# Four low-half buffers and five raw buffers in a two-layer encoder with experts

**Profiler page.** One profiled execution on the slowest core, in us unless ns is written; L12 is line 12 of the kernel. 1 busy time (PEld: TensorE's weight loads), 2 busy tenths in 40 slices (PEclk: granted clock), 3 DMA queues, 4 the chain that ended last, 5 costly groups with the idle time before them and its releaser, 6 DMA issues.

```text
span 1330.8 us, 17114 instructions
## 1 busy us (share of the span) xinstructions
PE 1273.2 (96%) x6193; PEld 1033.9 (78%) x6193; DVE 1138.2 (86%) x952; ACT 931.4 (70%) x752; POOL 92.1 (7%) x110
## 2 busy tenths in 40 slices
PE   7989999999999999999999999899999999999995
PEld 6977888888987777777877777777777787777774
DVE  5887644458988899998999999789999989999997
ACT  5555333345644788887888787778878887888873
POOL 1660000000830000000000000000000000000000
PEclk9999999999999999999999999999999999999998
DMA  9647555544452999999999999999999999999991
GB/s 319 221 140 242 190 185 186 186 148 155 160 189 79 386 376 367 393 398 406 409 409 407 378 409 394 408 373 392 397 378 405 398 409 409 408 393 397 397 407 75
DMA packets 133055, 425.20 MB, mean 320 GB/s; under 512 B 9009, under 2 KB 11345, under 8 KB 132961
## 3 DMA queue, kind: packets, MB, share of 16 engines
q1 hardware_dynamic: 131600, 420.21, 83.1%
q0 software_dynamic: 1216, 3.71, 1.0%
q10 hardware_dynamic: 144, 0.07, 0.0%
HBM read 422.91 MB, written 1.05 MB: 319 GB/s over the span
## 4 chain that ended last, share of the span: by engine, by line
PE 68%; DVE 16%; issue 9%; ACT 4%; SPq 1%; DMA 1%; DVEq 0%; ACTq 0%
PE bank L1815 18%; PE bank L1816 16%; PE bank L1817 16%; DVE w_lo L1197 8%; PE bank L2151 6%; PE bank L2152 5%; DVE w_lo L1219 2%; PE bank L2197 1%; DVE arena L1300 1%; ACT w_hi L844 1%; DMA raw<-in_w_in 1%; PE bank L2123 1%; ACT w_hi L824 1%; PE bank L2184 1%; PE bank L2108 1%
## 5 line engine op out<-in xcount | busy, mean ns | idle before, releaser
L1197 DVE TENSOR_TENSOR w_lo<-raw,w_hi 128x2048 fp32r<-128x2048 f32 x216 | 486.7, 2286 | 18.1 <-PE bank L1817 11.2
L824 ACT CAST w_hi<-raw 128x2048 fp32r<-128x2048 f32 x216 | 408.3, 1914 | 66.7 <-PE bank L1817 66.0
L1815 PE MATMUL bank<-w_hi,parts 128*128 128x512 f32 x824 | 332.4, 403 | 15.9 <-DVE w_lo L1197 5.9
L1816 PE MATMUL bank<-w_lo,parts 128*128 128x512 f32 x824 | 323.2, 392 | 0.0
L1817 PE MATMUL bank<-w_hi,parts 128*128 128x512 f32 x824 | 322.9, 392 | 0.0
L2151 PE MATMUL bank<-w_hi,parts 128*128 128x512 f32 x672 | 269.4, 401 | 7.7 <-ACT arena L1051 2.9
L2152 PE MATMUL bank<-w_lo,parts 128*128 128x512 f32 x672 | 263.5, 392 | 0.0
L1815 PEld LDWEIGHTS bank<-w_hi,parts 128*128 128x128 f32 x824 | 155.5, 189 | 68.3 <-issue 21.8
L1197 DVE TENSOR_TENSOR w_lo<-arena,w_hi 128x2048 fp32r<-128x2048 f32 x80 | 181.2, 2288 | 12.8 <-issue 5.3
L1219 DVE TENSOR_TENSOR w_lo<-raw,w_hi 128x2048 fp32r<-128x2048 f32 x60 | 138.6, 2311 | 60.0 <-PE bank L1817 45.5
L1817 PEld LDWEIGHTS bank<-w_hi,parts 128*128 128x128 f32 x824 | 155.4, 189 | 34.2
(11 more groups left out here) (263 smaller groups left out, 1270.3 us busy)
## 6 DMA issues: line engine op xcount, KB each, us to landing
raw<-in_wu_exp SPq DMA_DIRECT2D x79, 1024.0 KB, 9.2
raw<-in_wg_exp SPq DMA_DIRECT2D x73, 1024.0 KB, 7.9
raw<-in_wd_exp SPq DMA_DIRECT2D x64, 1024.0 KB, 10.0
arena<-in_wd_exp SPq DMA_DIRECT2D x32, 1024.0 KB, 10.4
arena<-in_wg_exp SPq DMA_DIRECT2D x26, 1024.0 KB, 10.2
arena<-in_wu_exp SPq DMA_DIRECT2D x22, 1024.0 KB, 8.4
raw<-in_w_in SPq DMA_DIRECT2D x20, 1024.0 KB, 5.8
tokens<-in_wd_exp SPq DMA_DIRECT2D x16, 1024.0 KB, 10.8
```

The costliest lines, as they stand in the source:

```text
L824: a.copy(to, ring[s]).then_inc(hi_ready, 1)
L1197: v.tensor_tensor(low(n), ring[s], high(n).bitcast(F32), ALU.subtract).then_inc(lo_ready, 1)
L1815: mm(psum, left[0], right[0], start=first, stop=False)
L1816: mm(psum, left[0], right[1], start=False, stop=False)
```

**Timings so far.**

| what | value |
|---|---|
| time, median of 3 runs | 1331.04 us (1327.87 to 1332.25) |
| the profiled execution: time, span | 1332.62 us, 1330.8 us |
| busy in the span | PE 1273.2 us, DVE 1138.2 us, ACT 931.4 us, POOL 92.1 us |
| from 480 to 700 us (experts) | PE 215.55 us, DVE 206.44 us, ACT 181.06 us of 220 us |
| the DMA engines there | 395 GB/s, share 1.02 |
| from 120 to 250 us (dense layer) | PE 130.00 us, DVE 70.15 us, ACT 57.74 us of 130 us |

**Computes.**

```python
def swiglu(x, wg, wu, wd):
    return (jax.nn.silu(x @ wg) * (x @ wu)) @ wd

def moe_swiglu(x, w_router, b_router, wg, wu, wd):
    logits = (x @ w_router).astype(jnp.float32) + b_router.astype(jnp.float32)
    top_v, top_i = lax.top_k(logits, TOP_K)
    top_w = jax.nn.softmax(top_v, axis=-1)
    combine = jnp.sum(jax.nn.one_hot(top_i, N_EXPERTS, dtype=jnp.float32) * top_w[..., None], axis=-2)
    out = jnp.zeros_like(x)
    for e in range(N_EXPERTS):
        out = out + combine[..., e:e + 1] * swiglu(x, wg[e], wu[e], wd[e])
    return out

def reference(x, ...):
    for l in range(DEPTH):
        mix = hybrid_mixer(x, w_in[l], ..., w_out[l])
        h = layer_norm(ALPHA * x + mix, ln1_g[l], ln1_b[l])
        if l % 2 == 0:
            f = swiglu(h, wg_dense[0], wu_dense[0], wd_dense[0])
        else:
            f = moe_swiglu(h, w_router[0], b_router[0], wg_exp[0], wu_exp[0], wd_exp[0])
        x = layer_norm(ALPHA * h + f, ln2_g[l], ln2_b[l])
    return x
```

**Modification.**

`w_lo` gets a fourth buffer (SPLIT = 4) and `raw` five in place of six (RAW = 5); both arrays are of 1 MB units, so the memory in use is the same. In the experts the ring has eight slots, and a pair's 84 units are laid out on them in seven rounds of eight and four of seven. DVE's subtractions run three units ahead (AHEAD = 3) where they ran two ahead: one more is made before mixer 0, and in the experts `subtract_expert(p, u + AHEAD)` names a unit further on. The index of the low buffer in the experts is now reckoned as that of the high one. In the norms the subtraction for the second row tile stands behind `tile` and `x_low` in place of ahead of them. The small parameters are still loaded behind the third weight unit (n == TT is n == 2). The load of the last norm's rows goes to the last slot of the ring, and its wait is worked out by the same formula, with the new ring.

```diff
--- before.py
+++ after.py
@@ -58,10 +58,10 @@
 
 
 UNIT = 2048
-RAW = 6
+RAW = 5
 
 HIGH = 4
-SPLIT = 3
+SPLIT = 4
 HI_AHEAD = HIGH - 1
 AHEAD = SPLIT - 1
 MIXER_KINDS = [(k, h) for k in "vqkpo" for h in range(2)] + [("w", h) for h in range(4)]
@@ -173,8 +173,8 @@
 IN_PAIR, IN_FIRST = Events(PAIR, False), Events(PAIR_FIRST, True)
 
 
-RING = 9
-SLOT = [s for n in (9, 9, 9, 9, 8, 8, 8, 8, 8, 8) for s in range(n)]
+RING = 8
+SLOT = [s for n in (8, 8, 8, 8, 8, 8, 8, 7, 7, 7, 7) for s in range(n)]
 assert len(SLOT) == PAIR_UNITS and PAIR_UNITS % SPLIT == 0 and PAIR_UNITS % HIGH == 0
 
 
@@ -291,8 +291,8 @@
 
         ln_old, ln_new = (shaped(arena[:, n:n + 2 * D], [2, D]) for n in (at[0] - 2 * D, 2048))
 
-        LAST_SLOT = 8
-        ln_last = shaped(raw[:, (MOE_UNIT0 + 4) % RAW, :], [2, D])
+        LAST_SLOT = RING - 1
+        ln_last = shaped(raw[:, (MOE_UNIT0 + RAW - 2) % RAW, :], [2, D])
         ln_mid = shaped(arena[:, ARENA - 2 * D:ARENA], [2, D])
         ln_rows = {1: ln_old, 2: ln_mid, 3: ln_new}
         rows = carve([4, T])
@@ -547,10 +547,9 @@
 
 
         assert at[0] <= ARENA - UNIT
-        assert (MOE_UNIT0 - LATE) % SPLIT == 0
-
-        ring = [raw[:, (MOE_UNIT0 + 5) % RAW, :], arena[:, ARENA - UNIT:], arena[:, 0:UNIT],
-                tokens[:].rearrange("p t d -> p (t d)")] + [raw[:, (MOE_UNIT0 + n) % RAW, :] for n in range(5)]
+
+        ring = [raw[:, (MOE_UNIT0 + RAW - 1) % RAW, :], arena[:, ARENA - UNIT:], arena[:, 0:UNIT],
+                tokens[:].rearrange("p t d -> p (t d)")] + [raw[:, (MOE_UNIT0 + n) % RAW, :] for n in range(RAW - 1)]
         assert len(ring) == RING and LAST_SLOT == RING - 1
 
         def uses(s):
@@ -585,7 +584,7 @@
             return w_hi[:, (MOE_UNIT0 - LATE + v) % HIGH, :]
 
         def low(v):
-            return w_lo[:, v % SPLIT, :]
+            return w_lo[:, (MOE_UNIT0 - LATE + v) % SPLIT, :]
 
         def halves(v, width):
 
@@ -613,7 +612,7 @@
                         sp.dma_start(gate_raw[:, l, :, :],
                                      w_in[l, :, GATE_COL:GATE_COL + 2 * HEADS].rearrange("(k p) h -> p k h", p=P)
                                      ).then_inc(gatew_in, 16)
-                if n == SPLIT - 1:
+                if n == TT:
                     sp.dma_start(cst[:, C_TRI:], consts[:, C_TRI:]).then_inc(consts_in, 16)
                     for (norm, gb), w in (((1, "g"), ln1_g), ((1, "b"), ln1_b), ((2, "g"), ln2_g), ((2, "b"), ln2_b)):
                         row = R_LN[(norm, gb)]
@@ -1474,11 +1473,13 @@
                     for n in range(2):
                         residual_half(s, t, n)
                     normalise(s, t)
-                    if s < 3 or t == 0:
+                    if t == 0:
                         ahead()
                     tile(s, t)
                     if s < 3:
                         x_low(s, t)
+                        if t:
+                            ahead()
                     else:
                         token_rows(s, t)
 
```

**Effect.** Run time went up by 1.3%.

| | before | changed |
|---|---|---|
| median | 1330.97 us (4 runs) | 1347.86 us (4 runs, 1344.74 to 1350.41) |
| ratio | | 1.0129 (95% interval 1.0099 to 1.0159) |
| span of the profiled execution | 1330.8 us | 1348.6 us |

A forecast was written before the change was run, and what follows sets the result against it. In the experts PE and DVE were taken to run at nearly the same pace, with the gain bounded by DVE's 11.6 us of waits for a low buffer. Sum: 1331 - 6 + 1 = 1326 us, range 1315 to 1337 us.

The forecast's parts named there:

- Ahead of the experts DVE's waits end 1.9 us later with a cast, mostly in stretches that PE bounds, and it comes to about nothing: Ahead of the experts, DVE's 45.5 us of waits for PE end 1.9 us later; the norms' move gives about as much back.
- The move of a subtraction in the norms gives some back: In two norms, one subtraction moved behind the tile gives back about as much as the later-ending waits cost.
- In the experts the gain is bounded by 11.6 us, and half of it, 6 us, is to be had: In the experts, DVE's 11.6 us of waits for a free low buffer bound the gain; about half, 6 us, was expected.
- The subtraction one place earlier delays the turns by 1 to 2 us: In the experts, hidden-row products and low halves come up to 2.3 us later; PE may wait 1 to 2 us.
- The loads reach as far as before: Weight loads lose one slot and gain one unit of DVE's lead, so their reach stays the same.
- The way to slower: DVE in lock step with ACT, some ten waits of a cast in the mixers and at the ends of expert blocks, 1341 us: In mixers and at expert blocks' ends, some ten 1.9 us waits for casts give 1341 us; any slower outcome had 0.20.

**Why the prediction was wrong.**

The prediction was 1326 us, 5 us faster; the kernel took 1347.86 us against 1330.97 us before.

The main cause: the subtraction of each unit was put three units ahead in the mixers, the dense layer and the norms too, as far ahead as ACT's cast of the same unit. There DVE and ACT wait for each other in turn: ACT's cast stands in its order behind SiLUs and exponentials that wait for DVE, and DVE's subtraction stands ahead of its next convolution and waits for that cast. Ahead of the experts DVE's waits for casts rose from 14.5 to 96.0 us, and the start of the experts moved from 424.6 to 453.3 us, 28.7 us. With the lead of three taken back ahead of the experts alone, all else of the change kept, the kernel took 1329.3 us; with the order of the norms taken back too, 1320.0 us. With that lead taken from mixer 1 on, in the norms' old order, it took 1333.4 us, and from the norm after the dense layer to the experts 12.6 us more than with the lead in the experts alone. With the lead kept everywhere and ACT's casts in the mixers moved ahead of that work, 1336.2 us: 11.6 us of the loss came back with DVE's program untouched. The rival cause, the raw buffer given away, falls: it alone, with nothing in return, took 1331.9 us.

Step by step:

- *Ahead of the experts DVE's waits end 1.9 us later with a cast, mostly in stretches that PE bounds, and it comes to about nothing.* This is the step that failed: 28.7 us (1.9 us of them at the very start, where kernels with one order of DVE's work differ by up to 4 us). The waits of DVE for PE (45.5 us) all lay in the dense layer, where PE is busy throughout, and that layer with the norm ahead of it did lose only 1.7 us (from +11.3 to +13.1 us, rounded). But the new waits don't stand where the old ones stood. A subtraction that had waited for nothing, or 0.18 us, now waits until ACT is through with its other work and one or two casts: 2.4, 2.4 and 4.2 to 4.4 us in each mixer, all on the chain between convolution, SiLU and attention. In mixer 0 the waits for casts came to 11.6 us in place of 2.3 us. The sum priced old waits and did not walk through ACT's order to find new ones.
- *PE's clock* was in no term. After a wait of 4.4 us the matmuls of 256 columns started 0.21 us apart instead of 0.12 us, at the lower of the two levels, for some 3 us; the granted clock from 60 to 140 us was 0.91 where it had been 1.00. What share of the 28.7 us this is was not separated. In one kernel with the old order there the clock fell behind the first norm as well, and norm and dense layer took 1.8 us more, so even the 1.7 us above may be the clock's.
- *The move of a subtraction in the norms gives some back.* It gave nothing back and cost. Made alone, with two units of lead ahead of the experts, it put that subtraction on PE's path and took the kernel from 1320.0 to 1329.3 us. In the changed kernel PE waits for no low half there, yet the norm after the dense layer lost 3.7 us: its first subtraction waits 1.65 us for a cast, and where the second one had stood DVE is idle for 2.05 us until PE has turned the rows.
- *In the experts the gain is bounded by 11.6 us, and half of it, 6 us, is to be had.* Right in direction, mis-sized: the gain was 10.9 us, 8.1 us of it in stretches that repeat from trace to trace. The reason given was wrong as well, and that the gain stayed under the bound is luck. The prediction held that the bound was DVE's waits for a free buffer, and that PE's longer waits for low halves came mostly from DVE being short of time, which no buffer mends. With the fourth buffer but no further lead those waits of DVE for PE are gone and nothing is gained (1333.7 us); the buffer does not mend PE's waits either (29.3 us in place of 29.4 us), but the lead does, with DVE as busy as before, so they were not a shortage of its time. It is the lead that counts: with it PE's weight loads waited 11.2 us for low halves in place of 29.4 us. That it helps by having a third unit ready when DVE turns to hidden rows and sums, which wait for PE, fits DVE's order but was not tried by itself.
- *The subtraction one place earlier delays the turns by 1 to 2 us.* The size fits: PE waits 1.8 us in three waits for DVE's narrow products ahead of the turns of stream B in the trace after, and not at all in the one before. It was not tried by itself.
- *The loads reach as far as before.* Right: one raw buffer less with nothing in return took 1331.9 us (ratio 1.0009, 0.9993 to 1.0025).
- *The way to slower: DVE in lock step with ACT, some ten waits of a cast in the mixers and at the ends of expert blocks, 1341 us.* In the mixers it was the right mechanism: five waits in each, of 0.7 to 4.4 us, 11.6 and 11.5 us together, ten in all. In the experts it was not: DVE's waits for casts rose from 9.1 to 47.8 us there, and the experts still got faster. It held only a share of the 0.20 given to slower, and the forecast left it out.

**What to carry to other kernels.**

A stage that runs ahead of a consumer needs distance from its own producer too. When two engines in fixed orders prepare the same unit, giving the second the lead of the first can turn a wait of the first into one of the second; look up where the producer's instruction stands in its order, and what that waits for, before moving the consumer's. A lead can differ by stage: three units where the engines stream (8 to 11 us gained) and two where they exchange small results gave the best kernel of this study, 1320.0 us. And a free buffer and a longer lead are two changes: test them apart.

**What the runs showed that was not expected.**

- The experts repeat closely from kernel to kernel: from the middle of pair 0 to that of pair 1 the five traces with a lead of three give 217.4 to 217.5 us, the three with a lead of two 219.4 to 219.5 us, whatever the ring, the number of low buffers and the loss ahead of them.
- Moving one subtraction of 2.3 us in each of two norms, with two units of lead ahead of the experts, cost 9 us: PE waited 5.4 us for it in the first and 5.3 us in the second, and behind the first wait the granted clock was 0.91 from 100 to 120 us and 0.92 from 120 to 140 us.
- Up to the first convolutions the kernels differ by more than their edits explain: with one order of DVE's program the copy of the parameters in mixer 0 started at 36.0 to 40.0 us in six traces. From there to the first residual these take 62.3 to 62.4 us. Small losses are better read between two such events than from the start.
